# Stores of turned expert rows divided by blocks of 32 partitions instead of by groups of 32 experts

### Which function is being tuned?

```python
def peer_ffn(h, w_query, sub_keys, expert_down, expert_up):
    ...
        u = jnp.take(expert_down, idx, axis=0)
        act = jax.nn.gelu(jnp.einsum('thkd,td->thk', u, xb).astype(jnp.float32), approximate=False)
        coef = (gw * act).astype(xb.dtype)
        vv = jnp.take(expert_up, idx, axis=0)
        return jnp.einsum('thk,thkd->td', coef, vv)
```

### What was edited?

In `turn_store` the four transfers of a chunk are cut along the tile's other axis. Before, store b took all 128 partitions and one group of 32 experts. Now store a takes the 32 partitions of one quarter of the row, with all four groups of experts. Bytes, number of transfers, the pieces' length in `rows_d` (512 floats, 2 KB) and the semaphore's counts are the same. SP waits for the turn once for a chunk instead of four times for the same value.

```diff
             def turn_store(c):
 
-                for b in range(4):
-                    sp.wait_ge(t_done, scaled(c, 2, 1, 2))
-                    at_row = scaled(c, P, 1, b * 32)
-                    dst = rows_d[at_row:at_row + 32, :] if isinstance(c, int) else rows_d[bass.ds(at_row, 32), :]
-                    sp.dma_start(dst.rearrange("j (a r) -> a j r", a=4), out_tile(c)[:, b, :]
-                                 ).then_inc(t_out[odd(c)], 16)
+                sp.wait_ge(t_done, scaled(c, 2, 1, 2))
+                at_row = scaled(c, P, 1, 0)
+                dst = rows_d[at_row:at_row + P, :] if isinstance(c, int) else rows_d[bass.ds(at_row, P), :]
+                dst = dst.rearrange("(b j) (a r) -> a j b r", b=4, a=4)
+                for a in range(4):
+                    sp.dma_start(dst[a], out_tile(c)[a * 32:(a + 1) * 32, :, :]).then_inc(t_out[odd(c)], 16)
```

### What did one profiled run look like?

How to read it: one execution, slowest core, us unless ns; L and a number is a source line. 1 busy time by engine, 2 the same in 40 slices (tenths; PEclk the granted TensorE clock), 3 DMA queues, 4 the chain that set the end, 5 groups by cost and what they waited for, 6 DMA issues and landing times.

```text
span 5357.9 us, 66035 instructions
## 1 busy us (share of the span) xinstructions
PE 4766.5 (89%) x24602; PEld 4264.1 (80%) x24602; DVE 2773.4 (52%) x4289; ACT 1654.3 (31%) x2209; POOL 2413.9 (45%) x1220
## 2 busy tenths in 40 slices
PE   3777778758888889999899899999999999999998
PEld 2656666546767777787788699999999999999997
DVE  6222222124454454552454458887777266666664
ACT  2211112113333434442222333332222333333332
POOL 2222222222222222223344347888777667677674
PEclk7888888879999999999999999999999999999999
DMA  9355544555655655564666456657999688888884
GB/s 332 128 170 175 170 169 165 171 188 207 216 204 199 213 207 211 210 216 160 255 249 257 154 194 201 202 193 245 363 353 357 241 298 312 308 314 312 308 314 150
DMA packets 364320, 1244.70 MB, mean 232 GB/s; under 512 B 41568, under 2 KB 107232, under 8 KB 306944
## 3 DMA queue, kind: packets, MB, share of 16 engines
q1 hardware_dynamic: 236432, 834.75, 44.2%
q0 software_dynamic: 49152, 268.67, 13.2%
q10 hardware_dynamic: 78576, 139.36, 7.8%
HBM read 1039.48 MB, written 201.59 MB: 232 GB/s over the span
## 4 chain that ended last, share of the span: by engine, by line
PE 48%; issue 42%; POOL 7%; DVE 1%; DMA 1%; ACT 0%; POOLq 0%; ACTq 0%; SPq 0%; DVEq 0%
PE bank L1130 7%; PE bank L1132 7%; PE bank L1131 7%; PE bank L1043 7%; PE bank L1047 7%; PE bank L1045 7%; POOL lo L637 6%; PE bank L726 2%; PE bank L728 2%; PE bank L730 2%; POOL lo L647 1%; PE bank L740 1%; POOL G_d L685 0%; DMA half<-ada_late 0%; DMA R<-xT 0%
## 5 line engine op out<-in xcount | busy, mean ns | idle before, releaser
L637 POOL TENSOR_TENSOR lo<-raw,hi 128x2048 fp32r<-128x2048 f32 x168 | 770.9, 4589 | 2167.2 <-ACT hi L1189 2167.2
L647 POOL TENSOR_TENSOR lo<-raw,hi 128x1024 fp32r<-128x1024 f32 x376 | 905.0, 2415 | 452.4 <-ACT hi L1506 448.4
L726 PE MATMUL bank<-xh,hi 128*128 128x512 f32 x2336 | 1018.3, 436 | 86.9 <-POOL lo L637 79.2
L728 PE MATMUL bank<-xl,hi 128*128 128x512 f32 x2336 | 945.6, 405 | 0.0
L730 PE MATMUL bank<-xh,lo 128*128 128x512 f32 x2336 | 944.2, 404 | 0.0
L1506 ACT ACTIVATE hi<-raw 128x1024 fp32r<-128x1024 f32 x528 | 547.0, 1057 | 928.0 <-PE bank L1047 762.9
L1872 DVE STREAM_TRANSPOSE turn_out<-turn_in 128x1024 f32<-128x1024 f32 x256 | 310.7, 1231 | 988.0 <-DMA rows_d<-turn_out 758.2
L1043 PE MATMUL bank<-xh,hi 128*128 128x384 f32 (+1 forms) x2176 | 740.5, 340 | 19.0 <-DVE xl L1784 8.7
L1045 PE MATMUL bank<-xl,hi 128*128 128x384 f32 (+1 forms) x2176 | 736.7, 339 | 0.0
L1047 PE MATMUL bank<-xh,lo 128*128 128x384 f32 (+1 forms) x2176 | 736.5, 338 | 0.0
L1130 PE MATMUL bank<-CH,hi 128*128 128x384 f32 x2048 | 693.6, 339 | 3.8 <-POOL lo L647 3.8
(11 more groups left out here) (319 smaller groups left out, 6564.1 us busy)
## 6 DMA issues: line engine op xcount, KB each, us to landing
raw<-stream SPq DMA_DIRECT2D x528, 512.0 KB
raw<-stream SPq DMA_DIRECT2D x168, 1024.0 KB, 13.1
turn_in<-stream SPq DMA_DIRECT2D x256, 512.0 KB, 7.0
rows_d<-turn_out SPq DMA_DIRECT2D x512, 256.0 KB
half<-ada_late SPq DMA_DIRECT2D x128, 512.0 KB, 4.5
arow<-stream SPq DMA_DIRECT2D x32, 1024.0 KB, 6.2
G_d<-dn_zero ACTq DMA_DIRECT2D x16, 1536.0 KB, 15.0
act_d<-etile ACTq DMA_DIRECT2D x128, 192.0 KB
```

What stands on the lines that cost most here:

```text
L637: nc.gpsimd.tensor_tensor(lo[s][:, :], raw[s][:, :], hi[s][:, :].bitcast(F32), ALU.subtract).then_inc(raw_used[s], 1)
L647: nc.gpsimd.tensor_tensor(lo_h[slot], raw_h[h % 4], hi_h[slot].bitcast(F32), ALU.subtract).then_inc(f_lo[h % 4], 1)
L726: nc.tensor.matmul(out, hi[slot][:, w], at_k(x[0], k), start=(k == 0), stop=False, skip_group_check=True)
L728: nc.tensor.matmul(out, hi[slot][:, w], at_k(x[1], k), start=False, stop=False, skip_group_check=True)
```

### How fast was the old version?

| what | value |
|---|---|
| device time, median of 3 runs (lowest, highest) | 5350.87 us (5349.27, 5366.56) |
| device time of the profiled execution | 5359.82 us |
| span of its trace | 5357.9 us |
| mean granted TensorE clock | 0.946 of full speed |
| PE / PEld / DVE / ACT / POOL busy | 89% / 80% / 52% / 31% / 45% |
| DMA, mean over the span | 232 GB/s |
| chunks turned between (first and last turn) | 185.1 and 2428.8 us |

### What happened to the run time?

The edit saved 9.0% of the run time.

The changed kernel takes 4870.12 us (median of 4 runs, 4864.12 to 4876.92) against 5350.98 for the one before (4 runs, 5349.27 to 5366.56). The ratio is 0.9096, 95% interval 0.9075 to 0.9117: 481 us or 9% faster. The forecast was 4951 us, 400 us faster, with a range from 4870. The direction was right; the forecast gain was a sixth too small, and the time lies on the lower edge of the range (in ratios a hair beyond it, 0.9096 against 4870 / 5350.87 = 0.9101).

The account below looks back on a forecast made before the run. Stores on four of 16 DMA engines were taken as the bound, PE next. Gains of 173 (attention), 79 (gate), 35 (attention's output) and 113 us (ten five-chunk heads) sum to 400: 5350.9 to 4951 us, range 4870 to 5070.

Parts of the forecast that it names:

- What bounds the kernel: Attention, gate and heads with five chunks: stores run on 4 of 16 DMA engines, and DVE waits 758.2 us for them.
- The count of end packets: SP's queue: 2,048 packets left for 512 stores, four each, so 4 engines; with 16 engines 6,144 packets more.
- The share of 0.50: Attention and gate: four engines always busy, twelve others 128/384 of it, gives the mean DMA share of 0.50.
- the three rivals: Half rate for stores from 32 partitions, 5050 us (0.14); engines stay four, 5351 (0.07); SP's issues bind, slower (0.03).
- The rate of 24.9 thousand bytes per us: Heads with five chunks: 2000 KB per busy engine in 82.3 us, taken as an engine's full rate.
- the allowance over PE's own time in attention: Attention: 12 us for each of nine units, 0.7 us of gaps in 27 others; 481 us instead of 654.
- the first delta head: First delta head: no gain in the sum, 10 us in the range's best end.
- DVE's wait: DVE's wait for rows_d, 758 us over the kernel, should fall under 100.
- The cycle from turn to turn: Attention's turn, store issue and landing: 8.2 to 13 us, taken as 10, with PE late next nearly everywhere.
- all best ends: Every stage at its largest gain, 203 + 90 + 48 + 128 = 469, and 10 from the first delta head: 4872 us.

Follow-up runs that it names:

- the runs with 2, 8 and 16 engines: Stores recut so DRAM's side starts with 2, 8 or 128, against the kernel before: 6567.36, 4934.34 and 4862.91 us.
- the tiny stores: Changed kernel's division with 2 KB stores, waits and issues kept, later gathers reading the input: 4853.12 us, ratio 0.9068 to the kernel before.

### Why was the prediction right or wrong?

*What bounds the kernel.* Right. The count of end packets (four a store) held, and the runs with 2, 8 and 16 engines moved the time as the theory says. The share of 0.50, which the forecast took for a second proof, agreed in part by luck. It assumed the four engines busy without a pause, but at the forecast's own rate their 384 KB need 15.8 of the 18.2 us; and the same formula gives (4 + 12 x 0.36) / 16 = 0.52 for the heads with five chunks, where the row shows 0.58. None of the three rivals came true: stores from 32 partitions are not slow, the number of engines did change, and SP does not bind.

*The rate of 24.9 thousand bytes per us*, taken from the heads with five chunks, held: two engines in the heads moved 3280 KB in 131.0 us, 25.6.

*The size.* The steps that failed are two terms of the sum: the allowance over PE's own time in attention, and the first delta head, which was put down at nothing. The sum, stage by stage, from the same marks in both traces:

| stage | before | after | gain | forecast |
|---|---|---|---|---|
| attention, to the gate's first evacuation | 654.5 | 451.6 | 203 | 173 |
| gate, to its last | 263.5 | 177.7 | 86 | 79 |
| output product, to its last evacuation | 96.0 | 52.5 | 43 | 35 |
| first delta head and first with five chunks | 175.6 | 134.7 | 41 | 11 |
| nine heads with five chunks | 740.7 | 629.5 | 111 | 102 |
| heads with four chunks | | | 0 | 0 |

The sum is 484 us, and the spans differ by 483. Of the 84 us by which the forecast's 400 was short, attention has 30, the first delta head 29, the ten heads with five chunks 10, the output product 8 and the gate 7.

The first term is attention, forecast at 173 us and measured at 203, its best end. The forecast had taken 12 us for each of the first nine units, where PE needs 10.6, and added 0.7 us of gaps and half clock to each of the 27 others; that is 9 x 1.4 + 27 x 0.7 = 31.5 us which no row of the trace before had shown. Measured, PE was busy 439 of 451 us, and the granted clock, 0.86 before, was 0.99.

The second term is one that the sum left out: the first delta head, which turns four chunks beside its products. It was put down as 0, or 10 in the range, and got about 29 us shorter. Its row in the trace before had the signs of the other stages, PE busy 60 of 94 us at a clock of 0.84:

```profile
1166.00:1260.00 94.00, 60.11 (x253) 47.48 (x252) 34.14 (x50) 22.93 (x31) 22.79 (x5) 0.84 0.64 232
```

At 0.220 us a matmul its 253 are 56 us. It takes 64 now (836 to 900 us), with PE busy 57.7 and a DMA share of 0.91.

*The marks.* Packets, stage lengths and heads were as said or better: 12.5 us a unit in attention (13 to 14), 11.8 in the gate (11 to 12), 70.0 a head (70 to 72), and in attention a DMA share of 0.76 (0.67) at a clock of 0.99 (over 0.93). DVE's wait was to fall under 100 and is 239.5. The cycle from turn to turn was guessed at 10 us and is 12.5 to 12.9; PE paces it now, so that the runs do not show how short it could be. The wait has at most a small price, as the tiny stores show, where nearly half of it stays. A forecast of the wait was no forecast of the time.

*The range.* It ended where all best ends come together (with 10 us for the first delta head, 479 in all). The other stages came to 455 of their 469 us, and the first delta head gave 19 more than its 10. The allowances were made stage by stage as if independent, but they hang on one thing: once the four engines are relieved, is there another bound or is it PE everywhere. The heads with four chunks had already given the answer, 269 of 280 us at clock 1.00.

### What carries over to other kernels?

Count the end packets of a queue against its transfers: a mean DMA share of a half can be four engines of sixteen near their limit. A store whose side in DRAM started with a small dimension (here the 4 quarters of a row) ran on that many engines; cut the same bytes so that it starts with a multiple of 16, as the 32 and 128 here. The tile's side had 32 partitions or more in every run, so that these runs say nothing of it. When a stage's neighbour with the same products already shows what PE needs, take that as the time of the stage once its wait is gone, keep no allowance without a row, and go through all stages, the short ones too.

### What did the runs show of the hardware?

- Stores (256 KB each; 128 KB with 2) ran on 2, 4, 8 or 16 DMA engines as the leading dimension on the side of DRAM was 2, 4, 8, and 32 or 128; SP's queue had 2, 4, 8 and 16 end packets for each store.
- A store of 256 KB from 32 partitions landed in 5.6 us in the median and one from 128 partitions in 5.7, on 16 engines each and beside the same loads.
- Issuing a store of 64 KB on 16 engines cost SP 0.5 us (16 in 8.03 us).
- The mean granted clock of attention, 0.86 with PE busy 483 of 654 us, was 0.99 with PE busy 439 of 451 us, for the same products.
